# Projections of a hybrid encoder: three 256-column matmuls in place of a 512- and a 256-column one

**Profiler page.** One profiled execution on the slowest core, in us unless ns is written; L12 is line 12 of the kernel. 1 busy time (PEld: TensorE's weight loads), 2 busy tenths in 40 slices (PEclk: granted clock), 3 DMA queues, 4 the chain that ended last, 5 costly groups with the idle time before them and its releaser, 6 DMA issues.

```text
span 2515.8 us, 43931 instructions
## 1 busy us (share of the span) xinstructions
PE 2483.6 (99%) x14063; PEld 2160.0 (86%) x14063; DVE 1938.5 (77%) x2872; ACT 1316.7 (52%) x1574; POOL 55.7 (2%) x43
## 2 busy tenths in 40 slices
PE   7999999999999999999989999999999999999998
PEld 6888888888888888888878888888888888888887
DVE  5788989898988786556567888888888877765565
ACT  5545454545465557555354454545454655665543
POOL 2000000000000000000010000000000000000000
PEclk9999999999999999999989999999999999999999
DMA  6566556565656666665546666555565666666654
GB/s 184 171 186 182 176 164 184 164 182 169 177 170 190 184 182 185 185 186 189 170 125 183 187 180 175 174 172 177 168 184 159 186 188 185 175 193 184 184 183 134
DMA packets 447923, 444.95 MB, mean 177 GB/s; under 512 B 17969, under 2 KB 445761, under 8 KB 447809
## 3 DMA queue, kind: packets, MB, share of 16 engines
q1 hardware_dynamic: 447808, 443.74, 59.3%
HBM read 441.59 MB, written 2.10 MB: 176 GB/s over the span
## 4 chain that ended last, share of the span: by engine, by line
PE 95%; DVE 2%; issue 2%; ACT 1%; SPq 0%; DVEq 0%; DMA 0%; ACTq 0%
PE ps L1256 56%; PE ps L1257 28%; PE ps L1273 5%; PE ps L1275 2%; PE px L1392 1%; PE px L1413 1%; PE px L1319 1%; DVE Hs L751 0%; PE px L1383 0%; SPq L289 0%; DVE HEAD L1030 0%; PE px L1333 0%; PE px L1400 0%; ACT YC L547 0%; PE px L1312 0%
## 5 line engine op out<-in xcount | busy, mean ns | idle before, releaser
L1256 PE MATMUL ps<-Hs,W 128*128 128x512 f32 x5120 | 1823.5, 399 | 8.5 <-DVE Hs L751 8.5
L1257 PE MATMUL ps<-Hs,W 128*128 128x256 f32 x5120 | 1443.4, 282 | 0.0
L690 DVE TENSOR_TENSOR W<-RAW,W 128x1024 fp32r<-128x1024 f32 x824 | 1020.3, 1244 | 448.6 <-ACT W L389 443.3
L389 ACT CAST W<-RAW 128x1024 fp32r<-128x1024 f32 x832 | 865.7, 1047 | 935.7 <-PE ps L1257 828.7
L1256 PEld LDWEIGHTS ps<-Hs,W 128*128 128x128 f32 x5120 | 964.8, 188 | 247.8 <-DVE Hs L751 11.3
L1257 PEld LDWEIGHTS ps<-Hs,W 128*128 128x128 f32 x5120 | 968.8, 189 | 0.3
L792 DVE SCALAR_TENSOR_TENSOR ACC<-CP,CWT,ACC 128x256 f32<-128x256 f32 x928 | 388.8, 480 | 0.0
L1256 PE MATMUL ps<-YC,W 128*128 128x512 f32 x1024 | 363.2, 397 | 0.0
L1257 PE MATMUL ps<-YC,W 128*128 128x256 f32 x1024 | 288.3, 282 | 0.0
L1256 PEld LDWEIGHTS ps<-YC,W 128*128 128x128 f32 x1024 | 192.2, 188 | 47.6
L1257 PEld LDWEIGHTS ps<-YC,W 128*128 128x128 f32 x1024 | 193.0, 188 | 0.0
(11 more groups left out here) (179 smaller groups left out, 978.7 us busy)
## 6 DMA issues: line engine op xcount, KB each, us to landing
RAW<-in_w_in_dram SPq DMA_DIRECT2D x640, 512.0 KB, 3.7
RAW<-in_w_a_dram SPq DMA_DIRECT2D x64, 512.0 KB, 3.3
RAW<-in_w_b_dram SPq DMA_DIRECT2D x64, 512.0 KB, 3.4
RAW<-in_w_out_dram SPq DMA_DIRECT2D x64, 512.0 KB, 3.8
M<-in_x_dram SPq DMA_DIRECT2D x2, 1024.0 KB, 8.5
HEAD<-in_b_in_dram SPq DMA_DIRECT2D x8, 256.0 KB, 3.6
out_dram<-M SPq DMA_DIRECT2D x4, 512.0 KB, 2.7
CP<-in_dw_w_dram SPq DMA_DIRECT2D x3, 128.0 KB, 4.3
```

The costliest lines, as they stand in the source:

```text
L389: nc.scalar.copy(WH[:, c, :, :], RAW[:, c, :, :]).then_inc(hi_made, 1)
L690: v.tensor_tensor(WL[:, c, :, :], RAW[:, c, :, :], WH[:, c, :, :].bitcast(F32), ALU.subtract).then_inc(lo_made, 1)
L1256: mm(bank, WH[:, c, kk, cols], act_in[:, kt, :], start=(kt == 0), stop=False)
L1257: i = mm(bank[:, S:2 * S], WL[:, c, kk, cols], act_in[:, kt, 0:S], start=False, stop=(kt == KT - 1))
```

**Starting point.**

- time, median of 3 runs: 2515.45 us (2513.81 to 2516.2)
- span of the profiled execution: 2515.8 us
- TensorE matmul (PE): 2483.6 us, 99% busy, 14063 instructions
- TensorE weight load (PEld): 2160.0 us, 86%, 14063 instructions
- VectorE (DVE): 1938.5 us, 77%
- ScalarE (ACT): 1316.7 us, 52%
- HBM reads: 441.59 MB, 176 GB/s over the span
- 512-column projection matmuls (L1256, L1273): 5120 + 1024 + 512 = 6656
- 256-column projection matmuls (L1257, L1275): 5120 + 1024 + 512 = 6656

**Computes.**

```python
h = rms_norm(x, norm_w)
u = h @ w_in + b_in                 # 2048 -> 10 parts of 2048, and 16 gates
q, k, v, o, z_a, gates, glu_a, glu_b, z_b, g_a, g_b = split(u)
y_a = branch_A(q, k, v, o, z_a, gates) @ w_a   # bidirectional mLSTM, 4 heads
y_b = branch_B(glu_a, glu_b, z_b) @ w_b        # convolution of width 31, LayerNorm
x = x + (sigmoid(g_a) * y_a + sigmoid(g_b) * y_b) @ w_out
```

**Change tried.** Both products that have a low part now add into the same 256 PSUM columns as the main one, in three matmuls, each with its own weight load. ScalarE copies the finished sum to T, and VectorE only copies it on to its place. The turned form (weights as the moving operand) is changed in the same way. In the last projection VectorE adds the sum to x in one operation rather than two.

```diff
@@ multiply
-                            bank, cols = ps[:, 2 * q + t, :], slice(t * P, t * P + P)
-                            mm(bank, WH[:, c, kk, cols], act_in[:, kt, :], start=(kt == 0), stop=False)
-                            i = mm(bank[:, S:2 * S], WL[:, c, kk, cols], act_in[:, kt, 0:S],
-                                   start=False, stop=(kt == KT - 1))
+                            bank, cols = ps[:, 2 * q + t, 0:S], slice(t * P, t * P + P)
+                            high, low = act_in[:, kt, 0:S], act_in[:, kt, S:2 * S]
+                            mm(bank, WH[:, c, kk, cols], high, start=(kt == 0), stop=False)
+                            mm(bank, WH[:, c, kk, cols], low, start=False, stop=False)
+                            i = mm(bank, WL[:, c, kk, cols], high, start=False, stop=(kt == KT - 1))
@@ multiply_turned
-                            bank = ps[:, 2 * q + s, :].rearrange("p (a b) -> p a b", a=2)
-                            mm(bank, Hs[:, kt, s * P:(s + 1) * P], W[:, c, :, kk, :],
-                               start=(kt == 0), stop=False)
-                            i = mm(bank[:, 1, :], Hs[:, kt, S + s * P:S + (s + 1) * P],
-                                   W[:, c, 0, kk, :], start=False, stop=(kt == KT - 1))
+                            bank = ps[:, 2 * q + s, 0:S]
+                            high = Hs[:, kt, s * P:(s + 1) * P]
+                            low = Hs[:, kt, S + s * P:S + (s + 1) * P]
+                            mm(bank, high, WH[:, c, kk, :], start=(kt == 0), stop=False)
+                            mm(bank, high, WL[:, c, kk, :], start=False, stop=False)
+                            i = mm(bank, low, WH[:, c, kk, :], start=False, stop=(kt == KT - 1))
@@ ScalarE, low_half, now summed_half (and low_out, now sum_out)
-                    nc.scalar.copy(T[:, q, :, :], ps[:, 2 * q:2 * q + 2, S:2 * S]
+                    nc.scalar.copy(T[:, q, :, :], ps[:, 2 * q:2 * q + 2, 0:S]
@@ VectorE, pair_out
-                v.tensor_tensor(dst, ps[:, 2 * q:2 * q + 2, 0:S], T[:, q, :, :], ALU.add
-                                ).then_inc(pairs_out, 1)
+                v.tensor_copy(dst, T[:, q, :, :]).then_inc(pairs_out, 1)
@@ VectorE, add_x
-                    v.tensor_tensor(xt, xt, ps[:, 2 * q:2 * q + 2, S:2 * S], ALU.add
-                                    ).then_inc(low_out, 1)
-                    dve.wait_ge(low_out, n + (k + 1))
+                    dve.sem_inc(sum_out, 1)
                     v.tensor_tensor(xt, xt, ps[:, 2 * q:2 * q + 2, 0:S], ALU.add
                                     ).then_inc(pairs_out, 1)
```

More of the change, by code:

```diff
@@ L175, in build_trunk @@
         multiplied = sem("multiplied")
-        low_out = sem("low_out")
+        sum_out = sem("sum_out")
         pairs_out = sem("pairs_out")
@@ L389, in split_hi, with summed_half @@
                 nc.scalar.copy(WH[:, c, :, :], RAW[:, c, :, :]).then_inc(hi_made, 1)
-            def low_half(n, k, bias=None):
+            def summed_half(n, k, bias=None):
                 act.wait_ge(multiplied, n * QC + (k + 2) * QC)
@@ L397, in low_half @@
                 if bias is None:
-                    nc.scalar.copy(T[:, q, :, :], ps[:, 2 * q:2 * q + 2, S:2 * S]
-                                   ).then_inc(low_out, 1)
+                    nc.scalar.copy(T[:, q, :, :], ps[:, 2 * q:2 * q + 2, 0:S]
+                                   ).then_inc(sum_out, 1)
                     return
                 for t in range(2):
-                    i = nc.scalar.activation(T[:, q, t, :], ps[:, 2 * q + t, S:2 * S], ACT.Identity,
+                    i = nc.scalar.activation(T[:, q, t, :], ps[:, 2 * q + t, 0:S], ACT.Identity,
                                              bias=bias(t))
-                i.then_inc(low_out, 1)
+                i.then_inc(sum_out, 1)
             def split_rest(n, k, first=1, last=QC):
@@ L412, in split_and_low @@
                 split_rest(n, k, 0)
-                low_half(n, k, bias)
+                summed_half(n, k, bias)
             def square_duo(l, d, tile, q):
@@ L470, in _ @@
                 split_rest(n0, 1)
-                low_half(n0, 1, glu_bias(0, 1))
+                summed_half(n0, 1, glu_bias(0, 1))
                 sigmoid_out(n0, 1, QB[:, 2:4, :], glu_sig)
@@ L482, in _ @@
                 split_rest(n0, 2)
-                low_half(n0, 2, glu_bias(1, 0))
+                summed_half(n0, 2, glu_bias(1, 0))
                 split_rest(n0, 3, 0, 1)
@@ L488, in _ @@
                 split_rest(n0, 3)
-                low_half(n0, 3, glu_bias(1, 1))
+                summed_half(n0, 3, glu_bias(1, 1))
                 sigmoid_out(n0, 3, QB[:, 2:4, :], glu_sig)
@@ L506, in _ @@
                     split_rest(n, 0)
-                    low_half(n, 0, bias(K_T))
+                    summed_half(n, 0, bias(K_T))
                     for i, first in enumerate((K_T + 2, Q_T, Q_T + 2, None)):
@@ L519, in _ @@
                         split_rest(n, i + 1)
-                        low_half(n, i + 1, None if first is None else bias(first))
+                        summed_half(n, i + 1, None if first is None else bias(first))
                     split_and_low(n, 5)
@@ L525, in _ @@
                     split_rest(n, 7)
-                    low_half(n, 7, bias(O_T + 2))
+                    summed_half(n, 7, bias(O_T + 2))
                     sigmoid_out(n, 7, SO_[:, 2:4, :], o_sig)
@@ L531, in _ @@
                     split_rest(n, 8, 2)
-                    low_half(n, 8, bias(Z_T))
+                    summed_half(n, 8, bias(Z_T))
                     split_rest(n, 9, 0, 1)
@@ L540, in _ @@
                             split_rest(n, 9, 2)
-                            low_half(n, 9, bias(Z_T + 2))
+                            summed_half(n, 9, bias(Z_T + 2))
                         act.wait_ge(pairs_out, n + (i + 11))
@@ L552, in _ @@
                     split_rest(n, 0)
-                    low_half(n, 0, lambda t: par(l, j * 2 + (B_CONV + 3 * KT + t)))
+                    summed_half(n, 0, lambda t: par(l, j * 2 + (B_CONV + 3 * KT + t)))
                     sigmoid_out(n, 0, QB[:, 0:2, :], ga_sig)
@@ L589, in _ @@
                 split_rest(n, 0)
-                low_half(n, 0, zb_bias(0))
+                summed_half(n, 0, zb_bias(0))
                 split_rest(n, 1, 0, 3)
@@ L594, in _ @@
                 split_rest(n, 1, 3)
-                low_half(n, 1, zb_bias(1))
+                summed_half(n, 1, zb_bias(1))
                 square_c(2)
@@ L599, in _ @@
                 split_rest(n, 2)
-                low_half(n, 2, zb_bias(2))
+                summed_half(n, 2, zb_bias(2))
                 split_rest(n, 3, 0, 1)
@@ L605, in _ @@
                 split_rest(n, 3)
-                low_half(n, 3, zb_bias(3))
+                summed_half(n, 3, zb_bias(3))
                 for j in range(4):
@@ L614, in _ @@
                     split_rest(n, g + 4, 3)
-                    low_half(n, g + 4, zb_bias(g + 4))
+                    summed_half(n, g + 4, zb_bias(g + 4))
                     silu_zb(g + 4)
@@ L619, in _ @@
                 split_rest(n, 7)
-                low_half(n, 7, zb_bias(7))
+                summed_half(n, 7, zb_bias(7))
                 silu_zb(7)
@@ L627, in g_b @@
                     split_rest(n, 0)
-                    low_half(n, 0, lambda t: par(l, j * 2 + (B_CONV + 4 * KT + t)))
+                    summed_half(n, 0, lambda t: par(l, j * 2 + (B_CONV + 4 * KT + t)))
                     sigmoid_out(n, 0, QB[:, 0:2, :], gb_sig)
@@ L644, in _ @@
                     split_hi(n + 2, g)
-                low_half(n, 1)
+                summed_half(n, 1)
                 act.wait_ge(m_sum, l * (N_GB // 2) + (N_GB // 2 + 1))
@@ L693, in pair_out @@
             def pair_out(n, k, dst):
-                dve.wait_ge(low_out, n + (k + 1))
+                dve.wait_ge(sum_out, n + (k + 1))
                 q = k % 2
-                v.tensor_tensor(dst, ps[:, 2 * q:2 * q + 2, 0:S], T[:, q, :, :], ALU.add
-                                ).then_inc(pairs_out, 1)
+                v.tensor_copy(dst, T[:, q, :, :]).then_inc(pairs_out, 1)
             def split_next(n, k):
```

**After the run.** The edit cost 1.6% of the run time.

The changed kernel takes 2557.31 us (median of 4 runs, 2554.85 to 2561.9) against 2515.26 us, a ratio of 1.0163 with a 95% interval of 1.015 to 1.0175: 42 us slower. The profiled execution spans 2555.4 us.

A forecast was written before the change was run, and what follows sets the result against it. TensorE, busy for 99% of the span, was taken as the bound through its projection matmul slots. To the 2,516 us came about 20 us for the split slots, less 2 us for VectorE's last addition: 2,533 us, between 2,495 and 2,590.

The forecast's parts named there:

- Two slots of 0.117 replace one of 0.230, about 20 us: Projection matmuls on TensorE: two 256-column slots replace one 512-column slot, about 0.003 us more per pair over 6,656 pairs.
- Thirty pairs of one stretch: TensorE's projection pairs from 320.04 to 330.45 us, 0.347 us each, from which the prediction took its slot times.
- the third weight load hides: Projections on TensorE: the additional weight load should overlap, as one begun at 600.32 already serves the matmul at 600.44.
- the 130 us feared: Slow-side tail in the projections: one weight load per 256 columns cannot be sustained, costing 0.02 us per pair.
- Off the path, 2 us for the last addition: End of a layer: the last projection loses one of two VectorE additions ahead of TensorE's next work; 2 us taken off.

**Why the prediction failed.**

**The main cause was not in the sum.** The prediction added up matmul slots, the times from one matmul's start to the next, and had no term for the supply of instructions to TensorE; it put this at nothing without a reason. With a third matmul and a third weight load per tile, the loop over the four heads grew from 1455 to 2095 TensorE instructions per turn in the trace, and TensorE no longer keeps it: at each of the six jumps back it stood still while the loop was fetched again. The queue that carries TensorE's instructions moved 114 packets in place of 34. With that loop written out, so that there is no jump, the changed kernel took 2528.55 us in place of 2557.31. So 28.8 of the 42 us are these six jumps, 4.8 us each. The trace gives the same size from the starts of the matmuls: the last weight pair of one head and the first of the next took 27.4 us more than before, over the six boundaries.

The Trainium skill, "Runtime: NRT & Kernel Launch", section "Instruction fetch mechanics", says that a taken branch to a target outside the current window of two pages forces a fetch of that page by DMA before execution goes on. The trace agrees on the fetch: TensorE stood still for 3.0 us between two starts (344.73 to 347.75), and an instruction packet that started behind the jump landed in that time, at 345.94. The same section of the Trainium skill gives pages of 256 instructions and TensorE room for 2048. On the limit the measurement decides: a body of 1455 recorded instructions, far more than two pages, ran its turns without a packet, and one of 1775, less than 2048 (five of the head's ten pairs back in the old form), was fetched again in every turn.

**The list of waits named the wrong releaser.** It put 16.9 us at the boundaries down to VectorE's copy of the last pair's sum. In the kernel with the loop written out the same copy ends as late, and TensorE is in the next head before it ends. With only the 512-column matmul split and VectorE's additions kept, the gaps were the same, but the list put most of them down to another VectorE operation.

**A gap cost more than its length.** After four of the six the granted clock fell to 0.50, which is 1.2 of 2.4 GHz. The windows of the changed kernel (us, PE busy and instructions, clock, DMA share, GB/s), after the second gap:

```profile
476.40:479.60 3.20, 3.12 (x14) 0.50 0.80 237
479.80:483.00 3.20, 3.10 (x27) 1.00 0.03 9
```

The window at the lower level holds 14 matmuls, the equally long one at the higher level 27; at 0.12 us each that is about 1.5 us lost. TensorE had been idle for 3.0 us just before. The list of waits has 16.9 and 2.3 us of idle time at the six boundaries, and four such stretches of the clock make about 6 us, together some 25 of the 27.4.

**"Two slots of 0.117 replace one of 0.230, about 20 us": right in kind, too large, and by luck not larger.** Between the two kernels with the loop written out the change costs 11.8 us net of the shorter wait told below, 0.0018 us per pair where 0.003 was predicted. The two slots as they were read differ by 0.004 us, which is 27 us and not 20, and unrounded, from the same rows, by 0.005. The stretch that they were read from ran at 0.347 us per pair; most of the kernel before ran at 0.353, alternately 0.346 and 0.361, and the changed one at 0.355 nearly everywhere, where three slots of 0.117 make 0.351. So old and new form were both taken too short, and part of the error cancelled. Thirty pairs of one stretch were not the mean of 6,656.

**That the third weight load hides: right.** Loads follow each other every 0.12 us, and a triple takes 0.355 us; the 130 us feared for the case that it does not hide did not come.

**"Off the path, 2 us for the last addition": right in kind, 1.2 us.** At each of the two ends of a layer TensorE resumed 0.6 us sooner; its wait there in the kernel before was 2.9 us in all and is now 1.7:

```profile
PE px L1312 <- ACT EW L418: 2.9, 2, 1.5
```

The copies, 0.42 us where the addition took 0.68, changed nothing else: with the halves still added by VectorE, and only the 512-column matmul split, the kernel took 2558.68 us.

So the forecast of 2533 us had the right direction, and its sum comes near the 2528.55 us that the change takes without the refetch. The measured 2557.31 lies in its range of 2,495 to 2,590, but not for a reason that it gave: the range was kept wide for the slots and the weight loads, and the rise was 42 us where 18 were forecast. It missed a cost that no matmul row of the kernel before shows.

**What to carry to other kernels.**

When a change multiplies the instructions in a loop, count the loop's body per engine and look at the instruction queue's packets: if they stay away during the turns, the body is held; if they come back each turn, every jump back can stall the engine by microseconds. The total of the packets does not tell: with the loop written out the changed kernel still moved 98, and lost nothing to them. Write such a loop out, or keep its body short (on TensorE here 1455 recorded instructions were held, 1775 were not). For a per-tile estimate average the starts over stretches of every stage, since two stretches of one kernel differed by 0.006 us per pair, more than the effect that was sought.

**What the runs showed of the hardware that was not expected.**

- The old pair of matmuls has a cadence that depends on the stretch: 0.347 us flat in some, alternately 0.346 and 0.361 in most, at the same granted clock of 1.00. Why was not tried.
- Writing the loop out costs nothing although it streams more code: 68 instruction packets in place of 34 for the kernel before, at 2516.73 us.
- Halfway measures did not help: with five of ten pairs back in the shorter form the kernel still took 2556.79 us. The gaps only split in two at each boundary, 22.4 us in twelve.
- At every jump back into a loop that was not held, in five kernels, the first matmul started 1.7 to 2.1 us after an instruction packet had landed. How long TensorE stood still followed from when that packet landed and from how much work was still to start at the jump. The first gap was 3.0 to 3.3 us where two packets started behind the jump, and 1.6 to 2.1 us where one did. With two heads in one body the loss was only 3.0 us in all. Why some jumps bring two packets stays open.
